# Rows of the second stage's first tile squared and normalised earlier, and the third x tile loaded later

### Which function is being tuned?

```
h = rmsnorm(x, g_mix) * (1 + sc1) + sh1
u, v, bg, cg, hin = split(h @ w_in)                 # stage A
a = gelu(u) * (tril(w_s) @ rmsnorm(gelu(v)) + b_s)  # chunks of 128 tokens, per head
b = bg * conv3(cg * hin)
x = x + gt1 * (concat(a, b) @ w_out)
h2 = rmsnorm(x, g_ffn) * (1 + sc2) + sh2            # stage B
x = x + gt2 * (square(relu(h2 @ w_ff1)) @ w_ff2)
y = rmsnorm(x, g_final)
```

### What does the change do?

ScalarE squares the rows of B's first tile right behind the last u of the last round, ahead of all C groups, where it did so after the second C group. VectorE takes the means behind the first C and h groups instead of behind the second B group, and normalises behind the first B group instead of behind the third. GpSimd issues the load of the first piece of w_ff2 behind the power of these rows. At the start, SyncE issues the loads of x of tile 2, and with them all that stands behind them in its queue (w_s, g_v and more), only once TensorE has done the first transposes (`ps_x`, 3). The `elif` in ScalarE's program changes nothing.

```diff
@@ -1035,20 +1035,20 @@
                 eng.activation(out=sw[1], in_=home["s_v"][:, 0:64], func=AF.Gelu_apprx_tanh).then_inc(*sv_done.up(0))
             if i + 1 < NT:
                 a_h(i + 1, 0)
+            else:
+                b_squares(0, 0)
+                b_squares(0, 1)
             ch(i, 0)
             ch(i, 1)
             if i + 1 < NT:
                 a_h(i + 1, 1)
-            else:
-                b_squares(0, 0)
-                b_squares(0, 1)
             ch(i, 2)
             if i + 2 < NT:
                 a_squares(i + 2, 0)
             ch(i, 3)
             if i + 2 < NT:
                 a_squares(i + 2, 1)
-            if i + 1 == NT:
+            elif i + 1 == NT:
                 b_h_out(0, 0)
                 b_h_out(0, 1)
         for i in range(NT):
@@ -1565,21 +1565,21 @@
             extra(i, 3)
             history(i)
             ch(i, 0)
+            if i + 1 == NT:
+                row_mean("B", 0, 0)
+                row_mean("B", 0, 1)
             ch(i, 1)
             b(i, 0)
+            if i + 1 == NT:
+                b_normed(0, 0)
+                b_normed(0, 1)
             extra(i, 4)
             ch(i, 2)
             b(i, 1)
             if i + 2 < NT:
                 row_mean("A", i + 2, 0)
-            elif i + 1 == NT:
-                row_mean("B", 0, 0)
-                row_mean("B", 0, 1)
             ch(i, 3)
             b(i, 2)
-            if i + 1 == NT:
-                b_normed(0, 0)
-                b_normed(0, 1)
             gated(i, 0)
             gated(i, 1)
             b(i, 3)
@@ -1807,8 +1807,6 @@
             if i in EARLY:
                 added(EARLY[i])
             extra(i, 2)
-            if i == NT - 1:
-                load_ff2(0)
             if i in MID:
                 added(MID[i])
             extra(i, 3)
@@ -1819,6 +1817,7 @@
             elif i + 1 == NT:
                 row_rs("B", 0, 0)
                 row_rs("B", 0, 1)
+                load_ff2(0)
             if i in LATE:
                 added(LATE[i])
         load_ff2(3)
@@ -1850,7 +1849,9 @@
 
         def load_a(i, j):
             b = A_X[i] + j
-            if i == 4:
+            if i == 2:
+                sp.wait_ge(ps_x, 3)
+            elif i == 4:
                 sp.wait_ge(ps_set, "scw")
                 sp.wait_ge(bsK_in, 0)
             elif i > 5:
```

### What did one profiled run look like?

One profiled execution on the slowest core, in us unless ns is written; L12 is line 12 of the kernel. 1 busy time (PEld: TensorE's weight loads), 2 busy tenths in 40 slices (PEclk: granted clock), 3 DMA queues, 4 the chain that ended last, 5 costly groups with the idle time before them and its releaser, 6 DMA issues.

```text
span 773.2 us, 15893 instructions; the slowest of 8 cores (767.7 to 773.2 us)
## 1 busy us (share of the span) xinstructions
PE 718.0 (93%) x5732; PEld 494.4 (64%) x5767; DVE 372.9 (48%) x804; ACT 262.9 (34%) x562; POOL 142.9 (18%) x154
## 2 busy tenths in 40 slices
PE   1469999999999998999999999999999999999996
PEld 0355577757576775764784784774874865855854
DVE  0232767776757655550553444434533543533523
ACT  3134235333334342441441350450440530531611
POOL 3231402645363352310010000000000000000000
PEclk9778999999999997999999999999999999999999
DMA  8999998967889658950211301202203201201001
GB/s 168 201 153 160 211 193 116 170 136 191 156 176 158 141 94 128 179 94 1 71 41 36 105 3 54 82 2 56 82 1 55 83 1 56 84 14 41 29 1 55
DMA packets 56034, 73.02 MB, mean 94 GB/s; under 512 B 14468, under 2 KB 43910, under 8 KB 55958
## 3 DMA queue, kind: packets, MB, share of 16 engines
q0 software_dynamic: 32304, 36.70, 33.6%
q1 hardware_dynamic: 23654, 35.30, 14.7%
HBM read 90.72 MB, written 14.86 MB: 137 GB/s over the span
## 4 chain that ended last, share of the span: by engine, by line
PE 82%; DVE 5%; DMA 5%; issue 3%; ACT 3%; POOL 1%; DVEq 0%; ACTq 0%; POOLq 0%
PE ps L675 29%; PE ps L683 25%; PE ps L425 10%; PE ps L520 7%; DMA win_u<-w_in 5%; PE ps L707 4%; PE ps L450 2%; DVE acc L1085 1%; ACT hb L846 1%; PE ps L620 1%; DVE hb L1085 1%; PE ps L366 1%; DVE z L1085 1%; PE ps L398 1%; ACT Cs L937 1%
## 5 line engine op out<-in xcount | busy, mean ns | idle before, releaser
L675 PE MATMUL ps<-hT,wff 128*128 128x256 bf16 (+1 forms) x2048 | 230.1, 275 | 1.7 <-DVE tmpy L1082 1.7
L675 PEld LDWEIGHTS ps<-hT,wff 128*128 128x128 bf16 x2048 | 200.5, 98 | 30.2 <-issue 2.2
L683 PE MATMUL ps<-wff,f1T 128*128 128x512 bf16 (+1 forms) x908 | 192.4, 372 | 1.0
L1703 POOL TENSOR_TENSOR stat<-stat,mhalf 128x1 f32<-128x1 f32 (+1 forms) x64 | 57.3, 895 | 542.2 <-DVE stat L1088 542.2
L957 ACT ACTIVATE rr<-ps,bF 128x256 f32<-128x256 f32 x256 | 117.8, 472 | 113.8 <-PE ps L675 65.0
L683 PEld LDWEIGHTS ps<-wff,f1T 128*128 128x128 bf16 x928 | 90.8, 98 | 101.4
L1082 DVE TENSOR_TENSOR f1T<-rr 128x256 bf16<-128x256 f32 x256 | 106.8, 425 | 78.1 <-ACT rr L957 76.8
L1082 DVE TENSOR_TENSOR tmpy<-ps,gt1B 128x512 f32<-128x512 f32 (+1 forms) x33 | 22.3, 675 | 129.6 <-PE ps L683 109.8
L968 ACT ACTIVATE tmpA<-X 128x1024 f32<-128x1024 f32 x14 | 14.8, 1057 | 153.5 <-DVE X L1082 153.5
L1725 POOL TENSOR_TENSOR X<-tmpx,X 128x512 f32<-128x512 f32 x32 | 41.9, 1319 | 22.6 <-DVE tmpx L1082 22.5
L1085 DVE SCALAR_TENSOR_TENSOR hb<-X,stat,g1B 128x1024 bf16<-128x1024 f32 x30 | 40.7, 1372 | 3.3 <-POOL stat L1703 3.3
(11 more groups left out here) (189 smaller groups left out, 624.7 us busy)
## 6 DMA issues: line engine op xcount, KB each, us to landing
wff<-w_ff POOLq DMA_DIRECT2D x16, 1024.0 KB, 17.7
ada<-w_ada POOLq DMA_DIRECT2D x12, 1024.0 KB, 22.2
X<-x_p SPq DMA_DIRECT2D x16, 512.0 KB, 12.3
y_p<-X SPq DMA_DIRECT2D x14, 512.0 KB, 2.9
x_scr<-X SPq DMA_DIRECT2D x12, 512.0 KB, 5.8
X<-x_scr SPq DMA_DIRECT2D x12, 512.0 KB, 4.0
wout<-w_out POOLq DMA_DIRECT2D x2, 1024.0 KB, 56.4
win_u<-w_in POOLq DMA_DIRECT2D x1, 1024.0 KB, 37.5
```

The source lines that it names most:

```text
L675: ins = eng.matmul(ps[:, 0:w], lhsT=wff1[p][:, k, o:o + 128], rhs=h[:, k, 0:w], start=(k == 0), stop=(k == 7))
L683: ins = eng.matmul(ps[:, 0:w], lhsT=f1T[:, k, rows(j)], rhs=wff2[:, k, lo:lo + w], start=(k == 0), stop=(k == 31))
L1703: return eng.tensor_tensor(out=out, in0=in_, in1=mhalf[:, 0:n], op=ALU.pow)
```

### How fast was the old version?

| what | value |
|---|---|
| median of 3 runs | 777.7 us (776.2 to 778.31) |
| profiled execution, its own time | 774.7 us |
| its span on the slowest core (core 6) | 773.2 us (the other cores 767.7 to 769.6) |
| TensorE matmul busy | 718.0 us (93%) |
| VectorE, ScalarE, GpSimd busy | 372.9, 262.9, 142.9 us |
| chain that ended last | PE 82%, DVE 5%, DMA 5%, issue 3%, ACT 3% |
| TensorE's waits for the weights `ada` at the start | 13.2 us in 2 waits |
| squares of the first B tile (ACT, L857) | from 286.34 us, two of 1.04 us |
| load of w_s, issue to landing | 27.2 us |

### Faster or slower?

The kernel now needs 0.95% less time.

The changed kernel takes 768.16 us (median of 4 runs, 768.0 to 768.3); the kernel before took 776.95 us beside it (median of 4, 774.52 to 778.31). The ratio is 0.9905, with a 95% interval of 0.9886 to 0.9924: 0.95% faster, by which the time falls some 7.4 us (the two medians differ by 8.8 us). Some executions of any of these kernels fall into a slower state of the chip, at a lower clock, and they are left out of every time and ratio here. The profiled execution took 768.3 us; its slowest core, core 7, has a span of 766.5 us, where core 6 had 773.2 us before.

A forecast was written before the change was run, and what follows sets the result against it. The prediction took TensorE to bound the kernel where the change acts. From 777.7 us it took 4.5 us for the turn and 1 us for the start, giving 772.2 us, between 767.5 and 776.5.

The forecast's parts named there:

- both terms: At the turn from mixing to feed-forward a gain counted as 4.5 us; at the kernel's start, 1 us.
- The chain through VectorE: End of mixing: squares done at about 284.5 us, normalising from about 288.8 to 291.3, transposes without a wait.
- The two waits that the forecast left: TensorE at the turn: some 1 us on a bank in the spatial part, 1 to 2 us for the turned copies.
- The clock: First feed-forward multiplications: up to 1.3 us more than the turn's 4 us if the clock stays up; 4.5 us counted.
- The start: Kernel's start: holding x of tile 2 gives the queue of u's weights more DMA engines until about 24 us; 1 us counted.
- The give-back: Kernel's start: the held loads come back before u's weights land, so only 1 us was counted.
- The way to a slower kernel: First tiles: spatial weights and scale land some 6 us too late and eat the gain, 779 us; slower had chance 0.06.

### Why was the prediction right, and which terms were off?

The change was forecast to gain 5.5 us, down to 772.2 us; it gained 0.95% (0.76 to 1.14%), some 7.4 us, down to 768.2 us. The direction, forecast with a chance of 0.82, and both places were right, and both terms were sized too small.

**The main cause.** About two thirds of the gain come from the turn from the mixing to the feed-forward. With the new order of ScalarE, VectorE and GpSimd at the turn alone, and x loaded as before, the kernel takes 0.9937 (0.9923 to 0.9952) of its time before, about 4.9 us less. On the slowest core before, core 6, GpSimd has added the rows of the first feed-forward tile by 283.1 us, but VectorE came to their means only behind the second B group, at 291.0 us, and normalised them behind the third, from 293.4 us on; TensorE, which bounds the kernel, then waited 3.6 us, and its granted clock was 0.50, the lower of its two levels (1.2 GHz), from 293.4 us, still within the wait, to 303.6 us. The place of VectorE's part decides: with ScalarE's squares moved forward alone the kernel takes 0.9991 (0.9978 to 1.0004) of its time, with VectorE's means and normalising moved forward alone 0.9946 (0.9926 to 0.9965). With the normalising moved ahead of VectorE's remaining C, h and B work, TensorE has other groups to multiply while it happens. The median core then needs 33.2 us instead of 38.6 us from the first v of the last round to the output projection of the last tile, and the 467.2 us behind that point stay as they were.

**The chain through VectorE.** The forecast let ScalarE finish the squares right behind GpSimd's addition, delay the first C group by nearly 2 us without harm, and VectorE normalise in time for the transposes. It came so. Counted from the first v of the last round, the forecast had the squares done after 17.5 us and the normalising begun after 21.8 us; core 2 after shows 17.5 and 21.8 us. The profile after names no wait of TensorE on these rows on any core, and the 2.97 us in which VectorE waits for the delayed C group (core 7) are off the path. The two waits that the forecast left were about 1 us on a bank and 1 to 2 us on the turned copies, which ScalarE writes behind its last C group; they measure 0.40 and 1.28 us.

**The clock.** The forecast gave the turn 4 us up to the first feed-forward block and up to 1.3 us more if TensorE's clock stays up in the first blocks, and counted 4.5 us. The turn gives 5.4 us on a median core, 4.7 us up to the first block and 0.7 us in the first four blocks, so the term was 0.9 us too small. More of it is the clock than the forecast had named. TensorE was slow ahead of the first block too, on the second transposes, the spatial part and a B group (core 2 before, timeline; its granted clock is 0.50 from 291.3 to 298.1 us):

```profile
286.02 1.04 PE L425 MATMUL ps<-hT,win_B 128*128 128x256 bf16 x8
...
290.65 0.61 PE L408 MATMUL ps<-identb,hb 128*128 128x128 bf16 x8 [3.59 <-DVE hb L1085]
...
291.84 1.01 PE L408 MATMUL ps<-identb,hb 128*128 128x128 bf16 x8 [0.59 <-DVE hb L1085]
...
295.00 1.89 PE L425 MATMUL ps<-hT,win_B 128*128 128x256 bf16 x8
...
296.68 4.67 PE L675 MATMUL ps<-hT,wff 128*128 128x274 bf16 x32
```

and core 2 after:

```profile
289.56 1.05 PE L425 MATMUL ps<-hT,win_B 128*128 128x256 bf16 x8
```

On this core the waits fall from 4.18 us (3.59 and 0.59) to 1.68 us (0.40 and 1.28), which is 2.5 us. The other 2.9 us of its 5.4 us are the same multiplications done faster: the B group in 1.05 us instead of 1.89, the first four feed-forward blocks in 3.95 us instead of 4.67, the rest in the transposes and the spatial part. So on this core the clock gives more than the waits. On six of the 8 cores the first four feed-forward blocks take 3.95 us, where the 8 cores before take 4.5 to 5.3 us. The other two, core 7, the slowest of that execution, among them, still have a granted clock of 0.50 there for some 3.4 us and take 5.6 us; with x loaded as before, all 8 cores take 3.95 us. The Trainium skill, TensorE: Matmul & The Clock Gate (Part 1: The HAM clock gate), says that the throttled clock is the default and that activity releases it; the trace agrees: on core 6 before, a B group of 8 multiplications took 1.04 us ahead of the wait of 3.6 us and 1.89 us behind it, and the granted clock was back at 1.00 (2.4 GHz) by 303.7 us, with TensorE at work from 294.8 us on.

**The start.** The forecast gave the hold of x 1 us: the loads of the weights would have more of the DMA engines for a while, and the held loads would come back. With the hold alone, and the turn as before, the kernel takes 0.9965 (0.9953 to 0.9977), some 2.7 us less, so this term was too small by 1.7 us. The give-back itself is there. Landing times, as medians of the 8 cores of a profiled execution: u's weights 41.8 us before and 37.0 us after, v's weights 62.1 and 63.9 us, w_s 36.7 and 46.8 us. TensorE therefore begins u 5 us earlier, and then waits for two pieces of w_ada, weights that it also needs at the start and that were there in time before (48.5 and 55.1 us before, 51.0 and 56.9 us after). The rows of core 7 (timeline), before:

```profile
54.02 0.96 PE L366 MATMUL ps<-siluT,ada 128*128 128x17 bf16 x32
...
58.62 0.96 PE L366 MATMUL ps<-siluT,ada 128*128 128x17 bf16 x32 [0.17 <-issue]
...
61.42 3.65 PE L425 MATMUL ps<-hT,win_u 128*128 128x256 bf16 x32
...
65.01 1.90 PE L490 MATMUL ps<-win_v,shT 128*34 128x512 bf16 x8
...
66.84 1.90 PE L450 MATMUL ps<-win_v,hT 128*128 128x512 bf16 x8
```

and after:

```profile
51.48 1.00 PE L366 MATMUL ps<-siluT,ada 128*128 128x17 bf16 x32 [2.46 <-DMA ada<-w_ada]
...
57.56 0.96 PE L366 MATMUL ps<-siluT,ada 128*128 128x17 bf16 x32 [1.69 <-DMA ada<-w_ada]
...
60.41 6.03 PE L425 MATMUL ps<-hT,win_u 128*128 128x256 bf16 x32
...
66.37 1.90 PE L490 MATMUL ps<-win_v,shT 128*34 128x512 bf16 x8
...
68.21 1.90 PE L450 MATMUL ps<-win_v,hT 128*128 128x512 bf16 x8
```

The lead is 2.5 us at the first of these pieces and 1.0 us at u of tile 2, and behind the waits of 2.46 and 1.69 us u of tile 2 runs at a low clock: 6.03 us for 32 multiplications instead of 3.65. At the first v this core is 1.4 us behind. The Trainium skill, DMA: Bandwidth & Descriptors (Queues, rings and completion order), says that each DMA engine takes the queues that have work for it in turn; the landing times agree: with less in SyncE's queue the weights come faster, and with the held loads back in it they come later than before.

**Why the time still falls.** The step that the forecast lacked is that the time is that of the slowest core, and that the start spreads the cores. Over 15 executions before and 5 with the hold alone, the median core gains 1.0 us (from 770.5 to 769.6 us), which is what the forecast counted, and the slowest core 2.5 us (from 773.9 to 771.4 us). That the slowest gains more is luck as far as the forecast goes. In the four profiled executions without the hold (the kernel before and three variants that leave the start as it was) 22 of the 32 cores take 5.4 to 5.7 us from u of tile 2 to the first v; the other 10, at least one in each execution, take 6.8 to 8.5 us. Core 6 of the kernel before is one of them. Three rows for the stretch from 60 to 76 us follow: core 7 of the kernel before, its core 6, and core 7 of the changed kernel. The first number behind the last count is the granted clock:

```profile
60.00:76.00 16.00, 15.38 (x117) 8.01 (x117) 5.44 (x16) 7.56 (x17) 5.40 (x4) 1.00 1.15 163
```

```profile
60.00:76.00 16.00, 14.80 (x107) 8.46 (x105) 3.73 (x12) 6.90 (x17) 2.41 (x3) 0.79 1.12 158
```

```profile
60.00:76.00 16.00, 16.00 (x95) 8.36 (x93) 4.50 (x13) 7.15 (x16) 4.16 (x4) 0.83 1.12 153
```

All 16 cores of the two profiled executions with the hold take 6.9 to 8.5 us for that stretch, so each pays for the low clock; but they come to it earlier, and their slowest is earlier too. The latest first v lies at 70.7, 71.3, 72.2 and 72.6 us without the hold, and at 68.5 and 69.4 us with it, and that difference of some 2.7 us is carried to the end: from there to the first v of the last round the kernel takes 196.3 us on core 6 before and 196.3 us on core 7 after. Why just these cores draw the low clock there without the hold was not settled, nor was a kernel tried that holds only some of these loads.

**The way to a slower kernel.** The forecast feared that w_s, the spatial weights, and their scale g_v, queued behind the held x, would land too late and eat the gain. They land at 46.8 and 50.4 us, some 10 us later than before, and nothing waits for them: on core 7 GpSimd takes w_s at 49.16 us, right behind the power for tile 2, and TensorE turns it at 53.99 us, where it did so at 57.09 us before.

### What carries over to other kernels?

A short chain that crosses engines (squares, mean, power, normalise, transpose) is as late as the latest place that any of its links has in its engine's program: with the squares moved alone the ratio was 0.9991, no gain clear of noise; with VectorE's links alone 0.9946; with both, and x loaded as before, 0.9937. The last two do not differ clearly as ratios, but in the profiles the turn takes 35.3 and 33.2 us. Look for the first wait of the bounding engine, follow it back to the link that could have run earlier, and put that link where the bounding engine still has independent work queued; count the slow clock behind the wait as well, which on core 2 was worth more than the wait itself (2.9 and 2.5 us). For loads at the start, check what lands later instead, and look at the slowest core rather than the typical one: a shift that gives the median core little may still shorten the kernel.

### What did the runs show of the hardware?

In one execution of the kernel before, the same 32 multiplications of u of tile 2 took 3.65 us on seven cores and 6.53 us on core 6. In the 16 us around them the granted clock was 1.00 on core 7 and 0.79 on core 6. Cores 1 and 6 began them at the same moment, at 62.18 and 62.19 us; core 1 was at its first v at 67.60 us, core 6 at 70.71 us. This draw is most of the 3.6 us by which core 6 ended behind core 1, the next slowest. A stretch at the low clock further ahead was neither needed for such a draw nor enough for it: core 6 had a granted clock of 0.50 from 27.2 to 47.6 us, but so had core 0 from 28.0 to 45.1 us, and it took 3.65 us; with the new order at the turn and x loaded as before, four cores took 4.9 to 5.1 us, and none had had such a stretch.
